# Another order of the first loads and norms in a one-core kernel: conditioning and mixer weights ahead of the context, the context's norm between mixer pieces

**Profile.** One profiled execution on the slowest core, in us unless ns is written; L12 is line 12 of the kernel. 1 busy time (PEld: TensorE's weight loads), 2 busy tenths in 40 slices (PEclk: granted clock), 3 DMA queues, 4 the chain that ended last, 5 costly groups with the idle time before them and its releaser, 6 DMA issues.

```text
span 1314.9 us, 28068 instructions
## 1 busy us (share of the span) xinstructions
PE 1289.4 (98%) x12467; PEld 667.1 (51%) x12467; DVE 434.1 (33%) x860; ACT 228.9 (17%) x392; POOL 17.5 (1%) x34
## 2 busy tenths in 40 slices
PE   9998999999999999999999999999999999999997
PEld 7756899999995333333333333533333333333333
DVE  5486699999763110201120030112002002011203
ACT  5264543433442000000000000000000000000002
POOL 0400000000000000000000000000000000000000
PEclk9999999999999999999999999999999999999999
DMA  9964398998655889999999999999799999999980
GB/s 390 357 236 167 141 370 339 398 351 307 232 225 198 355 325 402 420 420 372 411 421 369 412 419 375 405 405 412 317 409 421 375 402 421 418 373 411 420 349 33
DMA packets 60691, 459.68 MB, mean 350 GB/s; under 512 B 6944, under 2 KB 7200, under 8 KB 9248
## 3 DMA queue, kind: packets, MB, share of 16 engines
q1 hardware_dynamic: 60576, 457.92, 86.2%
HBM read 456.78 MB, written 1.11 MB: 348 GB/s over the span
## 4 chain that ended last, share of the span: by engine, by line
PE 89%; DVE 6%; ACT 2%; DMA 2%; issue 1%; DVEq 0%; SPq 0%; ACTq 0%
PE bank L2081 44%; PE bank L2094 22%; PE bank L1944 6%; PE bank L1692 3%; PE bank L1934 3%; DVE work L1044 2%; PE bank L1743 1%; PE bank L2061 1%; DVE split L1029 1%; PE bank L2051 1%; DMA ring<-in_ada 1%; PE bank L1878 1%; DMA ring<-in_mixout 1%; PE bank L1585 1%; PE bank L1864 1%
## 5 line engine op out<-in xcount | busy, mean ns | idle before, releaser
L2081 PE MATMUL bank<-ring,work 128*32 128x512 f32 (+1 forms) x6144 | 584.9, 539 | 1.1 <-DVE moe L1520 1.1
L2081 PEld LDWEIGHTS bank<-ring,work 128*32 128x32 f32 x6144 | 199.1, 110 | 377.4 <-issue 344.2
L2094 PE MATMUL bank<-ring,moe 128*32 128x512 f32 x2688 | 294.1, 592 | 0.0
L1520 DVE TENSOR_TENSOR moe<-moe,bank 128x256 f32<-128x256 f32 (+1 forms) x96 | 31.5, 383 | 658.4 <-ACT moe L940 658.4
L2094 PEld LDWEIGHTS bank<-ring,moe 128*32 128x32 f32 x2688 | 87.4, 110 | 197.6 <-issue 196.3
L940 ACT ACTIVATE moe<-bank 128x256 f32<-128x256 f32 (+1 forms) x96 | 27.4, 358 | 792.3 <-PE bank L2081 792.3
L1944 PE MATMUL bank<-split 128*128 128x256 f32 x1056 | 131.0, 284 | 1.1 <-DVE split L1029 0.9
L1944 PEld LDWEIGHTS bank<-split 128*128 128x128 f32 x1056 | 128.0, 192 | 3.2 <-DVE split L1029 1.4
L1029 DVE TENSOR_TENSOR split<-ring,split 128x2048 fp32r<-128x2048 f32 x33 | 75.5, 2290 | 11.0 <-PE bank L1692 5.9
L844 ACT ACTIVATE split<-ring 128x2048 fp32r<-128x2048 f32 x32 | 61.3, 1915 | 84.6 <-PE bank L1944 75.0
L1044 DVE SCALAR_TENSOR_TENSOR work<-ring,condp,work 128x512 f32<-128x512 f32 x98 | 73.7, 752 | 6.2 <-DMA ring<-in_ada 2.2
(11 more groups left out here) (255 smaller groups left out, 617.1 us busy)
## 6 DMA issues: line engine op xcount, KB each, us to landing
ring<-in_moe SPq DMA_DIRECT2D x336, 1024.0 KB, 13.3
ring<-in_ffn SPq DMA_DIRECT2D x16, 2048.0 KB, 9.5
ring<-in_ada SPq DMA_DIRECT2D x28, 1024.0 KB, 7.6
ring<-in_ada SPq DMA_DIRECT2D x10, 2048.0 KB, 10.1
ring<-in_mixout SPq DMA_DIRECT2D x2, 2048.0 KB, 8.5
ring<-in_fnet SPq DMA_DIRECT2D x2, 2048.0 KB, 8.9
ring<-in_mixa SPq DMA_DIRECT2D x2, 1024.0 KB, 17.4
tail<-tables SPq DMA_DIRECT2D x8, 256.0 KB, 17.8
```

The lines of the kernel that those rows point to most:

```text
L1520: nc.vector.tensor_tensor(gate_e[:, g, 0:n], gate_e[:, g, 0:n], bank[g][:, n:2 * n], ALU.mult).then_inc(e_hidden, 1)
L2081: last = mm(bank[g][c * QUAD:(c + 1) * QUAD, 0:count * P], x_group[:, 4 * half + k, j * CAP + g * QUAD:j * CAP + (g + 1) * QUAD], source[: ...
L2094: last = mm(bank[3 + n][c * QUAD:(c + 1) * QUAD, :], hiddenT[phase % 2][:, g, blk * QUAD:(blk + 1) * QUAD], source[:, j, n * 512:(n + 1) * ...
```

**Starting point.**

| | us |
|---|---|
| median of three runs | 1318.13 |
| lowest and highest run | 1317.87, 1319.13 |
| the profiled execution, its own time | 1316.65 |
| its span in the trace | 1314.9 |
| TensorE (PE) busy in the span | 1289.4 (98%) |
| VectorE (DVE) busy | 434.1 (33%) |
| ScalarE (ACT) busy | 228.9 (17%) |
| GpSimd (POOL) busy | 17.5 (1%) |
| HBM traffic, mean | 348 GB/s |

**Reference program.**

```python
sh1, sc1, g1, sh2, sc2, g2 = split(s_lat @ ada_w[i] + ada_b[i], 6)      # s_lat = silu(c)
cs1, cc1, ...              = split(s_ctx @ ada_w[i] + ada_b[i], 6)      # s_ctx = silu(c_ctx)
h  = rmsnorm(x,   norm_mix_g) * (1 + sc1) + sh1
hc = rmsnorm(ctx, norm_mix_g) * (1 + cc1) + cs1
cq_c, ckv_c, kr_c, pool_c = split(hc @ mix_in_w)     # context: only ckv_c and kr_c are used
cq_l, ckv_l, kr_l, pool_l = split(h  @ mix_in_w)     # latent: all four
```

**Modification.** SP: the context's load moves from fourth place to behind both halves of `mixa`. `con` is loaded in two parts: its first 259 columns (identity, mean, and the three scalars) in third place, the other 534 behind `mixb`, with a semaphore of their own, `con_rest_in`, on which GpSimd's pooling, the turn of the shift and VectorE's rope preparation wait.

ScalarE: the table load for Sqrt goes ahead of the wait for x; blocks 4 to 7 of both squares go to VectorE; the context's squares, root and gains are placed between mixer pieces. `gained` waits for each scaled block instead of all eight.

VectorE: squares of blocks 4 to 7 as a product; x is scaled in two parts (six blocks, `take_rows(0)`, two blocks); the context's reciprocal and products go behind the low parts of piece 3, in two parts.

TensorE: fourteen fillers at the start, not eight; five behind the mean of x (new) and five, not four, behind the first turn; the context's mean moves from ahead of `ada_unit(0, 2)` to between `mixin(2)` and `mixin(3)`; `ada_unit(0, 3)` moves from ahead of `mixin(1)` to behind its first product, and `ada_turn(1)` from behind its first product to behind its second.

The rest (the names of two semaphores joined into one, `picks_ready`) adds no instruction.

```diff
@@ sync
             sp.dma_start(xT[:, :], x_d).then_inc(x_in, 16)
-            sp.dma_start(con[:, :], con_d).then_inc(con_in, 16)
-            sp.dma_start(ctxT, ctx_d).then_inc(ctx_in, 16)
+            sp.dma_start(con[:, 0:CON_FIRST], con_d[:, 0:CON_FIRST]).then_inc(con_in, 16)
             unit_load(first_unit["ada0_2"])
...
             sp.dma_start(ring[:, at + half:at + UNIT], mixa_d[:, half:]).then_inc(unit_in[unit_slot(first_unit["mixa"])], 16)
+            sp.dma_start(ctxT, ctx_d).then_inc(ctx_in, 16)
             unit_load(first_unit["mixb"])
+            sp.dma_start(con[:, CON_FIRST:], con_d[:, CON_FIRST:]).then_inc(con_rest_in, 16)
             unit_load(first_unit["ada0_0"])
@@ scalar
+            nc.scalar.activation(small[:, 242:243], cond[:, 0, 2:3], ACT.Sqrt)
             act.wait_ge(x_in, 16)
             nc.scalar.activation(square[:, 0:4, 0:T], x[:, 0:4, :], ACT.Square).then_inc(half_squared, 1)
-            nc.scalar.activation(square[:, 4:8, 0:T], x[:, 4:8, :], ACT.Square).then_inc(squared, 1)
             act.wait_ge(con_in, 16)
-            nc.scalar.activation(small[:, 242:243], C("eps"), ACT.Sqrt)
-            act.wait_ge(ctx_in, 16)
-            nc.scalar.activation(square[:, :, T:TA], ctxT, ACT.Square).then_inc(squared, 1)
...
             mixer_highs("mixin", 1, 2)
             gained(0, 2, 4)
-            mixer_highs("mixin", 2, 4)
+            mixer_highs("mixin", 2, 3)
             act.wait_ge(gain_ready, 2)
-            gained(0, 4, 8)
+            gained(0, 4, 6)
+            mixer_highs("mixin", 3, 4)
+            act.wait_ge(ctx_in, 16)
+            nc.scalar.activation(square[:, 0:4, T:TA], ctxT[:, 0:4, :], ACT.Square).then_inc(half_squared, 1)
+            gained(0, 6, 8)
+            act.wait_ge(ctx_mean, 1)
+            nc.scalar.activation(rstd[:, T:TA], bank[3][:, 0:TC], ACT.Sqrt, bias=C("eps")).then_inc(ctx_root, 1)
+            mixer_highs("mixin", 4, 5)
             act.wait_ge(gain_ready, 3)
-            act.wait_ge(context_scaled, KD)
             gained(1, 0, 4)
-            mixer_highs("mixin", 4, 5)
+            mixer_highs("mixin", 5, 6)
             gained(1, 4, 8)
-            mixer_highs("mixin", 5, 6)
@@ vector
+            dve.wait_ge(x_in, 16)
+            nc.vector.tensor_tensor(square[:, 4:8, 0:T], x[:, 4:8, :], x[:, 4:8, :], ALU.mult).then_inc(squared, 1)
...
+            gained_lows(0, 4, 6)
             mixer_lows("mixin", 2, 3)
-            gained_lows(0, 4, 6)
+            dve.wait_ge(ctx_in, 16)
+            nc.vector.tensor_tensor(square[:, 4:8, T:TA], ctxT[:, 4:8, :], ctxT[:, 4:8, :], ALU.mult).then_inc(squared, 1)
             mixer_lows("mixin", 3, 4)
             gained_lows(0, 6, 8)
+            dve.wait_ge(ctx_root, 1)
+            link(nc.vector.reciprocal(rstd[:, T:TA], rstd[:, T:TA]))
+            scaled_ctx(0, 4)
+            dve.wait_ge(context_scaled, 4)
+            gained_lows(1, 0, 2)
+            mixer_lows("mixin", 4, 5)
+            scaled_ctx(4, 8)
+            gained_lows(1, 2, 4)
             dve.wait_ge(context_scaled, KD)
-            gained_lows(1, 0, 4)
@@ tensor
-            for _ in range(8):
+            for _ in range(14):
                 mm(bank[5][:, 0:T], ada_rows[:, 0:P], ada_rows[:, 0:T], start=True, stop=True)
...
             last.then_inc(mean_ready, 1)
-            pe.wait_ge(squared, 2)
-            for k in range(KD):
-                last = mm(bank[3][:, 0:TC], C("mean"), square[:, k, T:TA], start=(k == 0), stop=(k == KD - 1))
-            last.then_inc(ctx_mean, 1)
+            keep_warm(5, 5)
             pe.wait_ge(cond_ready, 1)
             ada_unit(0, 2)
             keep_warm(2, 5)
             ada_turn(0)
-            keep_warm(4, 5)
+            keep_warm(5, 5)
+
+            def context_mean():
+
+                pe.wait_ge(half_squared, 2)
+                for k in range(KD):
+                    if k == 4:
+                        pe.wait_ge(squared, 2)
+                    last = mm(bank[3][:, 0:TC], C("mean"), square[:, k, T:TA], start=(k == 0), stop=(k == KD - 1))
+                last.then_inc(ctx_mean, 1)
...
             mixin(0)
-            ada_unit(0, 3)
-            mixin(1, lambda: ada_turn(1))
+            mixin(1, lambda: ada_unit(0, 3), lambda: ada_turn(1))
             mixin(2)
+            context_mean()
             mixin(3)
             mixin(4)
```

More of the change, by code:

```diff
@@ L74 @@
 _at = 0
-for _name, _n in (("ident", P), ("mean", P), ("before", P), ("iota8", EXPERTS),
-                  ("slot_of", 2 * P), ("edge", NG * 2 * PAD), ("first_slot", MAX_ROUNDS + 1), ("slot_row", 2), ("eps", 1), ("inv_q", 1), ("inv_kv", 1), ("fold", EXPERTS), ("quad", QUAD), ("rot_quad", QUAD)):
+for _name, _n in (("ident", P), ("mean", P), ("eps", 1), ("inv_q", 1), ("inv_kv", 1), ("before", P), ("iota8", EXPERTS),
+                  ("slot_of", 2 * P), ("edge", NG * 2 * PAD), ("first_slot", MAX_ROUNDS + 1), ("slot_row", 2), ("fold", EXPERTS), ("quad", QUAD), ("rot_quad", QUAD)):
     CON[_name] = (_at, _at + _n)
@@ L1121, in _, with scaled_x, scaled_ctx @@
             link(nc.vector.reciprocal(rstd[:, 0:T], rstd[:, 0:T]))
-            for k in range(KD):
-                nc.vector.tensor_tensor(h_all[:, k, 0:T], x[:, k, :], rstd[:, 0:T], ALU.mult).then_inc(scaled, 1)
-            dve.wait_ge(ctx_root, 1)
-            link(nc.vector.reciprocal(rstd[:, T:TA], rstd[:, T:TA]))
+            def scaled_x(lo, hi):
+                for k in range(lo, hi):
+                    nc.vector.tensor_tensor(h_all[:, k, 0:T], x[:, k, :], rstd[:, 0:T], ALU.mult).then_inc(scaled, 1)
+            def scaled_ctx(lo, hi):
+                for k in range(lo, hi):
+                    nc.vector.tensor_tensor(h_all[:, k, T:TA], ctxT[:, k, :], rstd[:, T:TA], ALU.mult).then_inc(context_scaled, 1)
             def gained_lows(n, lo, hi):
@@ L1143, in _ @@
                 mixer_lows("mixin", m, m + 1)
-            for k in range(KD):
-                nc.vector.tensor_tensor(h_all[:, k, T:TA], ctxT[:, k, :], rstd[:, T:TA], ALU.mult).then_inc(context_scaled, 1)
             take_rows(1)
@@ L1162, in _ @@
             ins.then_inc(kr_gained, 1)
-            mixer_lows("mixin", 4, 5)
+            mixer_lows("mixin", 5, 6)
             gained_lows(1, 4, 8)
-            mixer_lows("mixin", 5, 7)
+            mixer_lows("mixin", 6, 7)
             take_rows(2)
@@ L1723, in _, with mixin @@
             ada_turn(0)
-            keep_warm(4, 5)
-            def mixin(m, between=None):
+            keep_warm(5, 5)
[6 more added lines that the diff above has]
+                last.then_inc(ctx_mean, 1)
+            def mixin(m, between=None, later=None):
                 u, k0, cols, _ = mixer_pieces[m]
@@ L1749, in mixin @@
                         between()
+                    if later and (left, right) == PRODUCTS[1]:
+                        later()
                 last.then_inc(mixer_used, 1)
```

24 lines of the change are left out of this document (13 added, 11 removed).

**Forecast.** The prediction took PE, busy 98% of the span, as the bound. With an unmoved mixer start, 3.55 - 0.4 + 0.65 + 1.5 = +5.3 us inside the mixer gave 1323.4 us, range 1320.1 to 1326.6.

**Effect.** New time over old: 1.0030, so close to no change.

Seven runs of the changed kernel have a median of 1322.21 us (1320.58 to 1324.04), seven of the kernel before beside them 1318.03. The ratio is 1.0030, with an interval of 1.0021 to 1.0040: slower by 4.2 us where 5.3 was forecast, inside the range of 1320.1 to 1326.6. The same kernel in a later session gave a median of 1322.89 and a ratio of 1.0045 (1.0031 to 1.0059). The profiled execution took 1322.03 us, 5.4 more than the one of before.

The account below looks back on a forecast made before the run.

Parts of the forecast that it names:

- Mixer start: At the first mixer piece on PE: it starts where it did, at 20.64 to 20.7 us, with fillers ending at 20.66.
- The 0.42 us: Between a mean's end on PE and its root on ACT, for both norms: the root comes 0.42 us behind.
- The mean inside the mixer: Between pieces 2 and 3: the context's mean adds eight matmuls to PE's full line, +3.55 us.
- The turn: Second turn, in piece 1: the old 0.36 us wait goes, -0.4; a new wait ahead of piece 2, +0.65 (0 to 1.2).
- The wait ahead of piece 4: Ahead of `mixin(4)`: PE waits for the serial chain behind the context's mean, +1.5 us, bounds 0.9 to 2.2.
- Steps 4 and 6, DVE's work: DVE's squares (1.22 us), low parts, later context scaling and rope columns in the mixer: all covered by PE's work.
- Sum: At `ada_unit(0, 0)`, behind the mixer pieces: all terms together, +5.3 us, so 43.2 instead of 37.90.
- Only the mean costs: Rival, in the mixer: the two new waits are covered by modelled records, +3.2 to +3.6 us, 1321.7; chance 0.12.
- Taken back at `mixout`: Rival, at `mixout`'s load: an emptier queue gives back up to 3.7 us, about +2, 1320.1; chance 0.07.
- The loads were the bound: Rival, from 20.6 us on: weights land 3.1 us sooner and the mean fills idle time, 1315.0 us; chance 0.05.
- The clock falls in the new waits: Rival, at piece 4 and the conditioning unit behind it: they run at half speed, +5.0 us more, 1328.4; chance 0.04.
- The link behind the mixer: Behind the mixer: `mixout`, issued at 60.7 us and landing 8.8 later, passes PE's delay on to all behind it.

Follow-up runs that it names:

- e11: The changed kernel run once more, with nothing altered: 1322.89 us, ratio 1.0045 to the kernel before.
- e1: The changed kernel with eight fillers at the start instead of fourteen: 1320.57 us, ratio 1.0024 to the kernel before.
- e5: The kernel before with fourteen fillers at the start instead of eight: 1319.83 us, ratio 1.0013 to the kernel before.
- e7: The changed kernel with the context's mean ahead of piece 2 and its squares ahead of the second turn: 1321.11 us, ratio 1.0018 to the kernel before.
- e8: The changed kernel with eight fillers, context loaded sooner, its squares all on ACT, its mean ahead of the mixer, second turn as before: 1316.92 us, ratio 0.9992.
- e2: The changed kernel with the second conditioning unit and its turn where they stood before: 1321.05 us, ratio 1.0028 to the kernel before.
- e10: The kernel before run once more, with nothing altered: 1318.61 us, ratio 1.0009 to its own like.
- e4: The changed kernel with the loads in the order of before: 1323.03 us, ratio 1.0038 to the kernel before.
- e6: The changed kernel with eight fillers and the second conditioning unit and turn where they were before: 1319.47 us, ratio 1.0015 to the kernel before.
- e9: e8 with ACT's context squares in two halves, PE's mean starting behind the first, and one filler less: 1315.88 us, ratio 0.9991 to the kernel before.
- e3: The changed kernel with the context's mean from two blocks of eight, six matmuls left out: 1320.54 us, ratio 1.0019 to the kernel before.

**Why the prediction was right, step by step.**

- **Mixer start.** Predicted 20.66, measured 20.64. The exact hit is luck: the same kernel starts it at 19.65 in e11, and errors cancelled. The mean of x began at 10.00 and not 9.4. ACT's root started 0.09 us behind the modelled end of the mean, not 0.42. And the five fillers behind the turn hold 1.97 us up to the mixer (18.67 to 20.64), not 2.2. The mechanism was right in part. e1 and e5, one from each kernel, show that the start is set by the fillers and by the chain from the mean of x through root, reciprocal and turn, and that six fillers at the head delay all of it by 2.4 us. What made room for them is the shorter chain (e1), together with the context's mean that left PE's line.
- **The 0.42 us.** This gap, taken from the earlier trace rows for both roots, was read as the way from PE to ACT. In the kernel before ACT was still busy with the context's squares when the mean of x ended at 11.12. Its line there (L698 the squares, L718 and L728 the roots):

```profile
9.72 1.91 ACT L698 ACTIVATE ring<-ring 128x2048 f32<-128x2048 f32 x1
11.54 0.46 ACT L718 ACTIVATE rstd<-bank,con 128x256 f32<-128x256 f32 x1
15.44 0.47 ACT L728 ACTIVATE rstd<-bank,con 128x256 f32<-128x256 f32 x1 [3.45 <-PE bank L1718]
```

The second root, with ACT free, starts 0.04 behind the end of its mean at 15.40, and that of the changed kernel likewise (36.07 to 36.11).
- **The mean inside the mixer.** Predicted 3.55, measured 3.44 (e7 less e8).
- **The turn.** Predicted -0.4 for the old wait of 0.36 and +0.65 for the new one. The stretch of before less that of e8, which has the same pieces and no wait, is 34.74 - 34.26 = 0.48; the new wait shows as 0.60 and is worth 0.81 (e2).
- **The wait ahead of piece 4.** Predicted 1.5. It shows as 1.04 and is worth 1.30, which is what is left of the 2.11 that e7 took off behind the 0.81 of e2. The chain is the predicted one of root, reciprocal, two products and two `gained`; what was too much in it is the gap of 0.42 again. In e7, with two pieces to hide behind, the wait is gone.
- **Steps 4 and 6, DVE's work.** DVE's square took 1.22 us as assumed (1.23 for x), and no wait of PE in the mixer is put down to DVE.
- **Sum.** +5.3 predicted, +5.07 at the issue of `mixout` in the profiles, of 3.44 - 0.48 + 0.81 + 1.30. No term is off by more than 0.2 us. The medians show +4.2 in one session and, in the other, +5.8 against the runs of before and +4.3 against e10. What the sum lacked is the spread of the start, which was taken as one number.
- **The rivals.** "Only the mean costs" falls with e2 and e7. "Taken back at `mixout`" falls with the table, and the load took 8.5 us where the rival needed 5 to 6. "The loads were the bound" falls with e4; and DMA is not busy 0.95 and more of each slice, as the prediction has it, but 0.54 in 52 to 56. "The clock falls in the new waits" did not happen: the mixer's 24 records behind the wait of 0.60 hold 3.11 us, those of before with no wait 3.10, and the 18 behind the wait of 1.04 hold 3.06, as in the earlier trace rows. The section of the Trainium skill that was set against it ("TensorE: Matmul & The Clock Gate", section "HAM oscillation — how this bites in real kernels") tells of waits for loads that are longer than any of these. It does not make this rival the likely one, as the prediction has it, and nothing here contradicts it. The falls in the attention, behind waits of 1.45 us (last section), are beyond what it tells.
- **The link behind the mixer.** The prediction had `mixout`'s load as the link, as before. In the changed kernel the chain there runs over PE and DVE's rope work instead, from 58 to 74 us; the load lands at about 68.9, and PE's part ends at 68.96. e10, the kernel before again, shows the chain over PE and DVE too, with the load landing at about 63.7 and PE's part ending at 63.72. The two links are that close in both kernels, and the sum is the same.

**What to carry to other kernels.**

When the busiest engine runs fillers while a chain on other engines goes on, real work can take their place at a small price, and the same work moved behind them costs its length and whatever chain starts at its end. Here the context's mean cost 1.41 us ahead of the mixer (e8 against e6) and 3.44 and a wait of 1.30 inside it. But the fillers are free only as far as they fill a wait: six more at the head of the chain delayed everything by 2.4 us. So ask of each moved operation what its engine did in the old place and does in the new one, and what must finish in series behind it before the engine goes on; ask it before asking which loads come sooner. A sooner load counts only when a wait for it ends last, as for `ada0_3` in e9, for the context in e8, and for x at the start of the kernel before, and for no load of weights in the kernel before up to the issue of `mixout`. And before you read a gap as the way from one engine to another, look whether the second engine was free.

**What the runs showed of the hardware.**

**The clock's rise at the start has a spread of almost three microseconds, and it costs half of that.** The same fourteen fillers, started at 1.30 us, end at different times: the next group, the mean of x, starts at 9.01 (e11), 9.24 (e2), 9.47 (e3), 9.99 (e4), 10.00 (the changed kernel), 10.33 (e5) and 10.42 (e7). Two of them, e11 and then e7, with the filler's records between 4 and 9 us (ns min/median/max) behind each:

```profile
1.30 7.87 PE L1727 MATMUL bank<-ring 128*128 128x256 f32 x28 [1.30 <-POOL ring L655]
...
9.01 3.62 PE L1733 MATMUL bank<-ring,con 128*128 128x256 f32 x16
...
L1727 PE MATMUL bank<-ring x23: 379/379/634, 3.6 to 8.8; 128*128 128x256 f32 x23
```

```profile
1.30 9.28 PE L1727 MATMUL bank<-ring 128*128 128x256 f32 x28 [1.30 <-POOL ring L655]
...
10.42 3.62 PE L1733 MATMUL bank<-ring,con 128*128 128x256 f32 x16
...
L1727 PE MATMUL bank<-ring x17: 379/554/634, 3.6 to 8.9; 128*128 128x256 f32 x17
```

The mean itself holds 3.62 in all. In the traces the first record of a granted clock, always the upper level (2.4 GHz), begins at 4.50 us in e11, then 4.96 (e2), 5.43 (e3), 6.48 (e4), 6.50 (changed), 7.16 (e5) and 7.35 (e7), in the order of the starts above. Ahead of it the fillers' records are of 634 ns, behind it of 379. (A window of the profile that lies ahead of that record reads 1.00 all the same.) From e11 to e7 the rise is 2.85 us later and the mean of x 1.41 us, half of it, since the fillers ahead of the rise run at half speed. With eight fillers the rise comes between 4.90 and 7.30 us, and part of its spread is hidden, since the first half of the squares is ready only at 7.1 to 7.6 us: the mean starts between 7.20 and 7.80 in all seven profiles with eight. A long row of fillers thus adds spread as well as length.

**The clock falls in the attention of some executions, of either kernel.** From the issue of `mixout` to the first output projection took 63.8 to 64.0 us in four of the fourteen profiles (before, e10, the changed kernel, e2), and all four show a granted clock of 1.00 in every window of 10 us from 80 to 120. It took 65.3 to 66.9 us in the other ten, and all ten show a window of 0.83 to 0.96 there. The same place in e10 and in e9, PE's timeline; L1864 and L1895 are the same sixteen records, the product of probabilities and values:

```profile
110.77 0.63 PE L1852 MATMUL bank<-con,ring 128*128 128x128 f32 x4 [0.97 <-ACT ring L797]
112.85 1.95 PE L1864 MATMUL bank<-ring 128*64 128x256 f32 x16 [1.45 <-ACT ring L797]
```

```profile
109.31 0.63 PE L1883 MATMUL bank<-con,ring 128*128 128x128 f32 x4 [0.97 <-ACT ring L800]
111.38 3.28 PE L1895 MATMUL bank<-ring 128*64 128x256 f32 x16 [1.44 <-ACT ring L800]
```

and the window of e9 (its length, busy us of PE, PEld, DVE, ACT and POOL, granted clock, DMA share, GB/s):

```profile
110.00:120.00 10.00, 7.55 (x44) 5.50 (x45) 6.55 (x17) 5.78 (x13) 0.00 (x0) 0.83 0.55 205
```

Behind waits of the same length, 0.97 and 1.45 or 1.44 us with four short matmuls between them, the sixteen records hold 1.95 us in one execution and 3.28 in the other, at a granted clock of 0.83 over the window, so at the lower level for part of it. In nine of the ten executions with a fall it comes at this product behind a wait of 1.44 or 1.45 us, with a wait of 0.41 to 0.97 shortly ahead of it. In e1 it comes elsewhere, at a conditioning unit behind a wait of 1.83 us for its load (3.43 us held instead of 1.95). In the changed kernel's two executions the fall is there once (e11, 90 to 100 us, 0.83) and absent once. What decides between the two is not shown here. It makes single profiles of this kernel differ by 1.3 to 3 us behind the mixer, and is why the conclusions above go by the issue of `mixout` and by medians. It also names a cost that none of these kernels has touched: waits of PE in the attention, whose price in most executions is more than their length.
